# The passes of split products as the outer loop

### What is the reference?

```python
def first_block(x, c, ...):
    h = layer_norm(x)
    for l in range(DEPTH):                      # DEPTH = 2, D_MODEL = 1024
        u = h * (1.0 + sc1) + sh1               # scale and shift from c @ w_ada[l]
        y = mixer(u, w_in[l], ..., w_a[l], w_b[l], w_out[l], slopes)
        h = layer_norm(DN_ALPHA * h + g1 * y, ln1_g[l], ln1_b[l])
        u = h * (1.0 + sc2) + sh2
        y = (jax.nn.silu(u @ w1[l]) * (u @ w3[l])) @ w2[l]
        h = layer_norm(DN_ALPHA * h + g2 * y, ln2_g[l], ln2_b[l])

def mixer(u, w_in, ...):
    z = u @ w_in                                # mLSTM, dilated attention and gates share z
    y_a = mlstm_branch(...) @ w_a
    y_b = dilated_attention(...) @ w_b
    return (sigmoid(g_a) * y_a + sigmoid(g_b) * y_b) @ w_out

def second_block(x, ...):
    for i in range(DEPTH):
        proj = rms_norm(x, norm1_w[i]) @ w_in[i]    # state space model and windowed attention
        ...
        x = x + mixed @ w_out[i]
        g, u = split(rms_norm(x, norm2_w[i]) @ w_up[i])
        x = x + (jax.nn.silu(conv(g)) * u) @ w_down[i]
    return rms_norm(x, final_norm_w)
```

### What does the change do?

The three passes become the outer loop in `project`, `project_tokens` and `w2` of the first block, and in `project` and `accumulate` of the second: the first pass runs over all eight blocks (or output tiles), then the second, then the third. The number of matmuls, their operands and the place where each adds up stay. In `project`, the waits for parts of the input (`parts`, which only `wo` has) stand in the first pass. `project_first`, `wb`, the last chunk of `w2`, `accumulate_last`, `gate` and `av2` keep the order of before.

```diff
@@ first block
+        def passes(w, x):
+            return list(enumerate([(w[0], x[0]), (w[0], x[1]), (w[1], x[0])]))
+
         def project(step, x, parts=None):
             out = bank(step)
             for half in range(2):
                 hi, lo = (w.rearrange("p (k n) -> p k n", k=KT) for w in split(step, half))
-                for kt in range(KT):
-                    if parts and kt in parts:
-                        pe.wait_ge(*parts[kt])
-                    m = product(out[:, half * T:(half + 1) * T], (hi[:, kt, :], lo[:, kt, :]),
-                                (x[0][:, kt, :], x[1][:, kt, :]), kt == 0, kt == KT - 1)
+                for n, (a, b) in passes((hi, lo), x):
+                    for kt in range(KT):
+                        if parts and kt in parts and n == 0:
+                            pe.wait_ge(*parts[kt])
+                        m = pe.matmul(out[:, half * T:(half + 1) * T], a[:, kt, :], b[:, kt, :],
+                                      start=n == 0 and kt == 0, stop=n == 2 and kt == KT - 1)
                 m.then_inc(s_used, 1)
...
@@ project_tokens
-                for kt in range(KT):
-                    m = product(out[:, tt * T:(tt + 1) * T], (x[0][:, kt, t], x[1][:, kt, t]),
-                                (hi[:, kt], lo[:, kt]), kt == 0, kt == KT - 1)
+                for n, (a, b) in passes((hi, lo), x):
+                    for kt in range(KT):
+                        m = pe.matmul(out[:, tt * T:(tt + 1) * T], b[:, kt, t], a[:, kt],
+                                      start=n == 0 and kt == 0, stop=n == 2 and kt == KT - 1)
             m.then_inc(s_used, 2)
...
@@ w2
-                    for n in range(KT):
-
-                        m = product(MB[n // 2][:, n % 2 * T:(n % 2 + 1) * T],
-                                    (hi[:, n * P:(n + 1) * P], lo[:, n * P:(n + 1) * P]),
-                                    (hid_hi[:, 2 * i + kt, :], hid_lo[:, 2 * i + kt, :]),
-                                    i == 0 and kt == 0 and n % 2 == 0, i == FP - 1 and kt == 1,
-                                    skip_group_check=True)
+                    for p, (a, b) in passes((hi, lo), (hid_hi[:, 2 * i + kt, :], hid_lo[:, 2 * i + kt, :])):
+                        for n in range(KT):
+                            m = pe.matmul(MB[n // 2][:, n % 2 * T:(n % 2 + 1) * T], a[:, n * P:(n + 1) * P], b,
+                                          start=i == 0 and kt == 0 and p == 0 and n % 2 == 0, stop=False,
+                                          skip_group_check=True)
                     m.then_inc(s_used, 1)
...
@@ second block: project is changed alike; accumulate
-                for n in tiles:
-
-                    m = product(banks[n // 2][:, n % 2 * T:(n % 2 + 1) * T],
-                                (hi[:, n * P:(n + 1) * P], lo[:, n * P:(n + 1) * P]),
-                                (x[0][:, tile + kt, :], x[1][:, tile + kt, :]),
-                                first and kt == 0 and n % 2 == 0, last and kt == 1, skip_group_check=True)
+                for p, (a, b) in passes((hi, lo), (x[0][:, tile + kt, :], x[1][:, tile + kt, :])):
+                    for n in tiles:
+                        m = pe.matmul(banks[n // 2][:, n % 2 * T:(n % 2 + 1) * T], a[:, n * P:(n + 1) * P], b,
+                                      start=first and kt == 0 and p == 0 and n % 2 == 0,
+                                      stop=last and kt == 1 and p == 2, skip_group_check=True)
                 if KT - 1 in tiles:
                     m.then_inc(s_used, 1)
```

### Where does the old version spend its time?

One profiled execution on the slowest core, in us unless ns is written; L12 is line 12 of the kernel. 1 busy time (PEld: TensorE's weight loads), 2 busy tenths in 40 slices (PEclk: granted clock), 3 DMA queues, 4 the chain that ended last, 5 costly groups with the idle time before them and its releaser, 6 DMA issues.

```text
span 1953.3 us, 37190 instructions
## 1 busy us (share of the span) xinstructions
PE 1893.3 (97%) x15666; PEld 1812.2 (93%) x15666; DVE 1426.4 (73%) x2581; ACT 1039.0 (53%) x1601; POOL 23.1 (1%) x36
## 2 busy tenths in 40 slices
PE   6999999999999999999999999999999999999998
PEld 5999999999999999999999988879999988799998
DVE  7887686687668876877765558996766689967665
ACT  3564575354446645664544435665655455655554
POOL 1100000000002000000000000000000000000000
PEclk7999999999999999999999999999999999999999
DMA  8556545558764565555475634332655343325552
GB/s 322 201 184 236 201 168 201 189 192 300 259 220 144 184 235 192 186 185 200 148 278 195 205 137 159 124 109 87 233 194 192 124 172 131 109 87 204 185 194 87
DMA packets 52770, 358.98 MB, mean 184 GB/s; under 512 B 5995, under 2 KB 8651, under 8 KB 9980
## 3 DMA queue, kind: packets, MB, share of 16 engines
q1 hardware_dynamic: 52476, 356.54, 51.0%
q10 hardware_dynamic: 128, 0.07, 0.0%
HBM read 355.41 MB, written 1.08 MB: 183 GB/s over the span
## 4 chain that ended last, share of the span: by engine, by line
PE 82%; DVE 11%; ACT 3%; DMA 2%; issue 1%; SPq 0%; ACTq 0%; DVEq 0%
PE projected L486 36%; PE projected L1548 18%; PE mixed L486 8%; PE mixed L1548 6%; PE projected L1566 2%; DVE W L2159 2%; DVE w_lo L1490 1%; DVE w_lo L403 1%; PE mixed L648 1%; DMA w_mod<-in_first_ada_dram 1%; PE projected L1602 1%; PE mixed L1701 1%; PE mixed L1674 1%; PE mixed L552 1%; PE mixed L565 1%
## 5 line engine op out<-in xcount | busy, mean ns | idle before, releaser
L403 DVE TENSOR_TENSOR w_lo<-raw,w_hi 128x1024 fp32r<-128x1024 f32 x340 | 408.8, 1226 | 196.5 <-ACT w_hi L753 195.1
L753 ACT ACTIVATE w_hi<-raw 128x1024 fp32r<-128x1024 f32 x338 | 349.2, 1056 | 291.3 <-PE projected L486 231.9
L486 PE MATMUL projected<-u_hi,w_hi 128*128 128x256 f32 x1728 | 485.6, 281 | 5.9 <-DVE w_lo L403 3.1
L486 PE MATMUL projected<-u_lo,w_hi 128*128 128x256 f32 x1728 | 479.6, 278 | 0.0
L486 PE MATMUL projected<-u_hi,w_lo 128*128 128x256 f32 x1728 | 479.5, 277 | 0.0
L486 PEld LDWEIGHTS projected<-u_hi,w_hi 128*128 128x128 f32 x1728 | 325.2, 188 | 10.6 <-issue 9.7
L486 PEld LDWEIGHTS projected<-u_hi,w_lo 128*128 128x128 f32 x1728 | 325.3, 188 | 0.0
L486 PEld LDWEIGHTS projected<-u_lo,w_hi 128*128 128x128 f32 x1728 | 324.9, 188 | 0.0
L1490 DVE TENSOR_TENSOR w_lo<-raw,w_hi 128x1024 fp32r<-128x1024 f32 x200 | 241.0, 1223 | 106.0 <-ACT w_hi L1847 105.9
L1847 ACT ACTIVATE w_hi<-raw 128x1024 fp32r<-128x1024 f32 x200 | 206.9, 1054 | 123.6 <-PE projected L1548 103.5
L1548 PE MATMUL projected<-u_hi,w_hi 128*128 128x256 f32 x960 | 269.6, 281 | 0.6 <-DVE w_lo L1490 0.6
(11 more groups left out here) (399 smaller groups left out, 3843.4 us busy)
## 6 DMA issues: line engine op xcount, KB each, us to landing
raw<-in_stream_dram SPq DMA_DIRECT2D x324, 1024.0 KB, 4.9
w_mod<-in_first_ada_dram SPq DMA_DIRECT2D x8, 1024.0 KB, 15.2
band<-bias_rows SPq DMA_DIRECT2D x1, 3072.0 KB, 13.6
x<-in_xT_dram SPq DMA_DIRECT2D x1, 1024.0 KB, 4.8
out_dram<-uf SPq DMA_DIRECT2D x4, 256.0 KB, 2.5
tri<-in_tri_dram SPq DMA_DIRECT2D x2, 384.0 KB, 4.1
c<-in_c_dram SPq DMA_DIRECT2D x1, 512.0 KB, 6.4
mask<-in_mask_dram SPq DMA_DIRECT2D x1, 384.0 KB, 25.5
```

The costliest lines, as they stand in the source:

```text
L403: eng.tensor_tensor(part(w_lo, step, half), raw_half(step, half), part(w_hi, step, half).bitcast(F32), ALU.subtract).then_inc(s_lo_dve, 1)
L486: m = pe.matmul(out, a, b, start=start and n == 0, stop=stop and n == 2, **kw)
L753: act.activation(part(w_hi, step, half), raw_half(step, half), ACT.Copy).then_inc(s_hi, 1)
```

### How fast was the old version?

| what | value |
|---|---|
| time, median of 3 (lowest to highest) | 1957.51 us (1952.1 to 1957.7) |
| profiled execution: its time, its span | 1955.35 us, 1953.3 us |
| PE busy, PEld busy | 1893.3 us (97%), 1812.2 us (93%) |
| DVE busy, ACT busy | 1426.4 us (73%), 1039.0 us (53%) |
| granted TensorE clock, mean (1 is full speed) | 0.993 |
| matmuls | 15,666 |

### Faster or slower?

Run time stayed within half a per cent, up by 0.26%.

Over 20 executions of each kernel the changed one took 1959.38 us in the median (1953.11 to 1969.2) and the one before 1955.03 us (1947.72 to 1957.71). The ratio is 1.0026 with a 95% interval of 1.0014 to 1.0037, so the change costs 5.1 us (2.7 to 7.2): slower, by under 0.4%. The two medians by themselves differ by 4.4 us. The profiled execution of the changed kernel took 1957.68 us, its span is 1955.6 us (1953.3 us before), and the granted TensorE clock is 0.994 in the mean (0.993).

What follows compares the result with a forecast made beforehand. TensorE was taken to bound the kernel almost everywhere. Nothing for the reordering and 2.7 us of added waiting in two layers, on the kernel's earlier median, gave 1,960 us, with a range of 1,943 to 1,977 us.

Steps and rivals of the forecast that it cites:

- The new order is free in the chunks themselves: In the split products' matmuls: steps stay even at 113.3 ns whatever the weights or destination, so reordering costs nothing.
- The wait of `wo` grows by 1.36 us in each layer: At block 6 of the first output chunk: 6 matmuls ahead instead of 18, 12 x 113.3 ns more idle.
- the prediction's sum: Over the whole kernel: nothing for the bulk, 2.7 us of added idle in two layers, giving 1,960 us.
- The second pace of 117.8 ns: After the wait at block 6, 60 matmuls take 117.8 ns each; the new order may redistribute both paces, either direction.
- The prediction's way to the slower side: First block's projections, 5,184 matmuls, all falling from 113.3 to 117.8 ns: 23 us, ending at about 1,981 us.
- as much idle time is added: At the first output chunk's block 6: the wait comes up to 1.36 us earlier, adding equal idle; 2.7 us in two layers.

### Why was the prediction right, and what it left out?

**The new order is free in the chunks themselves: right.** The prediction read an even step of 113.3 ns in all three passes and took the reordering for nothing. The step is 113.3 ns in the same place after the change, and the mean over the kernel 114.70 against 114.80 ns. With the order of before put back in `wo` alone, and the new one everywhere else, the ratio to the kernel before is 1.0004 (0.9987 to 1.0021). This interval alone would still allow 4 us; the steps of the profiled pair show no such loss.

**The wait of `wo` grows by 1.36 us in each layer, 2.7 us in all: right in size.** `wo` (the mixer's output matrix) waits for parts of its input at blocks 0, 4 and 6. With the passes outermost only 6 matmuls stand ahead of block 6, where 18 stood before. TensorE waited 1.9 us for it in two layers before and 4.6 us after.

**The main cause of the measured 5.1 us (2.7 to 7.2) is `wo` alone, by this wait and by what follows from it.** With only `wo` in the new order the kernel had a ratio of 1.0025 (1.0005 to 1.0045), about as much as with the whole change on the same chip, 1.0031 (1.0014 to 1.0047). The second half of it was not in the prediction's sum: after the longer idle of 2.29 us TensorE may be granted half its clock. Where that happens the granted clock is 0.50 behind the wait, 8 matmuls take 1.70 us (212.5 ns each) where they take 0.91 us at full clock, and some 15 matmuls at 100 ns more are 1.5 us in each layer. With idle matmuls that fit in the wait, in one profile, the clock stays at 1.00, and `wo` takes 25.3 us in each layer, from the matmul ahead of it to its own last one, instead of 26.7 to 26.9. The loss is not made good later. From the first matmul of `wo` in the first layer to that in the second it is 552.1 us in the kernel before, 553.4 us in the profile of the change in which the clock held, and 555.0 and 555.5 us in the two in which it fell. So `wo` costs 2.7 us where the clock holds in both layers and some 5.7 us where it falls in both, and the measured 5.1 us lies between. The Trainium skill's page "TensorE: Matmul & The Clock Gate", under "What's actually happening", says that the array's clock is gated by how busy it has been recently and has two levels, 1.2 and 2.4 GHz; the rows agree, with a granted clock of 1.00 and 0.50 and steps of 113.3 and 212.5 ns.

The fall does not come each time. In profiles with an idle of 2.29 us in `wo` it came in 6 of 8 waits (in none of the two of the change's first profile), with 0.93 us in none of 4, with 3.1 us in 1 of 2, and with the wait filled in none of 4. How often it comes over all executions can be estimated from their mean granted clocks. One fall takes about 0.0009 off that mean: in the kernel with the new order in `wo` alone, three windows of 2 us had 0.86, 0.50 and 0.78, together 1.7 us of clock lost in a span of 1961.5 us. On one chip the mean was 0.9914 with the change (12 executions) and 0.9927 before (23), on another 0.9914 (12) and 0.9922 (35). By this rough estimate (each clock is given to 0.001) an execution of the changed kernel has 0.9 to 1.5 falls more, worth 1.3 to 2.2 us, and with the 2.7 us of the wait the change costs 4.0 to 4.9 us. With the wait filled, by idle matmuls that ran for 4.18 us, the mean was 0.9930 over 12 executions, so by the same estimate no extra falls are left.

That an idle of this length can have such a price stood in the trace of the kernel before. There, behind the first 60 us, TensorE is idle three times for more than 2 us, and behind one of these idles it has half its clock (the second row is a window of 2 us: length, TensorE busy, granted clock, DMA share, GB/s):

```profile
1144.47 3.58 PE L1659 MATMUL projected<-sqn,ones_d 128*128 128x256 f32 x8 [2.27 <-ACT sqn L1868]
...
1146.00:1148.00 2.00, 2.00 (x6) 0.50 0.00 0
```

In all nine profiles of this case, from 60 us to the last matmul, 17 of the 37 idles of 2.27 to 3.06 us had such a fall, and none of the shorter ones, which last 1.57 us at most. A fall behind one idle doesn't mean one behind the next: there the three profiles of the changed kernel have 1, 3 and 2 falls in all, that of the kernel before 1.

**The second pace of 117.8 ns: a risk rightly named, with no sign that the change brings it.** The prediction let the new order deal the two paces out otherwise, in either direction. In the profiled pair TensorE holds the same pace in the same long stretches, but the paces do differ from one execution of the changed kernel to the next. A small shift of their shares can't be told from so few profiles; the kernel with the old order in `wo` alone, at 1.0004, speaks against a costly one. The prediction's way to the slower side, a first block that falls to 117.8 ns throughout (1,981 us), was not seen.

So the predicted 1,960 us lies close to the measured 1959.38 us partly by luck. The sum was the kernel's earlier median of 1957.51 us and 2.7 us; over more executions that median is 1955.03 us, and the cost by the ratio is about twice the sum, 5.1 us. The step that fell short was "as much idle time is added": the price of the longer idle was taken as the idle alone.

### What carries over to other kernels?

When a loop order is changed, look for waits inside the loop, not only at its ends: how much work stands ahead of each wait decides what it costs, and the rest of the loop may be free. Count a longer idle of TensorE twice: once for itself, and once for the matmuls behind it, whose granted clock has to be read in the windows. Look in the trace at hand for idles of that length and read the clock behind them; here the kernel before had one. Idle matmuls in the wait save the second part, if they are shorter than the wait; here 2.17 us of them did in the one execution profiled, and 4.18 us gave all of it away.

### What did the runs show of the hardware?

A matmul of 128x256 in fp32r showed two steady paces at a granted clock of 1.00, 113.3 and 117.8 ns, and it can keep one of them for a whole feed-forward of the second block. TensorE by windows of 100 us (length, busy with its matmuls, granted clock, DMA share, GB/s), in the two feed-forwards of the second block; first the profile of the change, which has the paces of the kernel before there:

```profile
1400.00:1500.00 100.00, 100.00 (x885) 1.00 0.56 192
1800.00:1900.00 100.00, 100.00 (x851) 1.00 0.53 186
```

The run with the waits of `wo` put first:

```profile
1400.00:1500.00 100.00, 100.00 (x884) 1.00 0.57 198
1800.00:1900.00 100.00, 100.00 (x885) 1.00 0.56 197
```

The change once more:

```profile
1400.00:1500.00 100.00, 100.00 (x851) 1.00 0.53 184
1800.00:1900.00 100.00, 100.00 (x851) 1.00 0.54 190
```

885 matmuls in 100 us are 113.0 ns each and 851 are 117.5. From its first matmul with the down projection to its last, a feed-forward of the second block takes 158.1 to 158.8 us at the one pace and 164.2 to 164.9 us at the other. These 6 us come and go between executions of the same kernel and are more than the change costs; how much of the scatter they make is not shown. What chooses the pace was not tried. The same page of the Trainium skill gives, under "Back-to-back issue gap", the columns over 2.4 GHz and 2.5 ns for an isolated matmul; by that an estimate for 256 columns is 109.2 ns. Both measured paces are longer, and the measurement decides.

Loading the same weights a second time in a row was no cheaper in this stream than loading others: the step was 113.3 ns with the repeats (the kernel before) and without.
